# One layer of a hybrid attention and retention backbone on eight cores: other slots for the x tiles' norm, transposes and modulation, and the context's values behind the first block's keys

### Which function is being tuned?

```python
# per layer; DEPTH = 1, D_MODEL 1024, BATCH 8, SEQ 4096, CTX_LEN 256
hx = _modulate(_rmsnorm(x, norm1_g[l]), sh1, sc1)
hc = _modulate(_rmsnorm(ctx, norm1_g[l]), csh1, csc1)
(xq, xk, xv, xrq, xrk, xrv, xrg, xga, xgb) = jnp.split(hx @ w_in[l], IN_OFFSETS, axis=-1)
(cq, ck, cv, crq, crk, crv, crg, cga, cgb) = jnp.split(hc @ w_in[l], IN_OFFSETS, axis=-1)
...
# each query: softmax over its 8 x 16 neighbourhood (with bias) and all 256 context keys
o_na = _na_latent(grid(xq), grid(xk), grid(xv), kc_na, vc_na, na_rpb[l])
...
# chunkwise recurrent retention, 2-D rotary q and k, both directions, from the context's states
o_ret_x, _, _ = _bi_retention(q_r, k_r, _heads(xrv, RET_HEADS), ret_log_decay_fwd[l], ret_log_decay_bwd[l], s_f, s_b)
o_ret = _ret_output(o_ret_x, xrg)
x = x + g1 * _merge(o_na, o_ret, xga, xgb, w_proj_na[l], w_proj_ret[l], w_out[l])
hx2 = _modulate(_rmsnorm(x, norm2_g[l]), sh2, sc2)
x = x + g2 * _conv_ffn(hx2, w_up[l], conv_w[l], conv_b[l], w_down[l])
return _rmsnorm(x, final_norm_g)
```

### Which lines change?

For the blocks from the third on, an x tile's transposes and modulation move from the fifth of its seven slots (in the middle of a query tile's attention) to the first of them (between two query tiles). One transpose of rotary queries and keys in four goes one slot earlier. The scaling on ScalarE is now issued one slot ahead of the transposes instead of two, the squares seven slots ahead instead of four, and GpSimd's mean and power five instead of four. At the start the order of the groups changes: the four key groups of the first block come ahead of the two groups of the context's values.

```diff
--- before.py
+++ after.py
@@ -501,7 +501,7 @@
                 + [("q", n, c) for c in range(4)]
                 + [(kind, n, t) for t in range(4 * n, 4 * n + 4) for kind in ("rq", "rk", "r0", "r1")])
 
-    groups = ([("k", 8, c) for c in range(4)] + [("v", 8, 32), ("v", 8, 33)] + [("k", 0, c) for c in range(4)]
+    groups = ([("k", 8, c) for c in range(4)] + [("k", 0, c) for c in range(4)] + [("v", 8, 32), ("v", 8, 33)]
               + [("v", 0, t) for t in range(4)] + [(kind, 8, t) for t in (32, 33) for kind in ("rk", "r0", "r1")]
               + [("q", 0, c) for c in range(4)] + [(kind, 0, t) for t in range(4) for kind in ("rq", "rk", "r0", "r1")])
     for n_ in range(1, 8):
@@ -546,9 +546,9 @@
     x_at, q_at, o_at = {}, {}, {}
     for m in range(3, 34):
         n_, i_ = divmod(m - 2, 4)
-        x_at[i_ if n_ == 0 else 25 + 4 * i_ if n_ == 1 else slot0(n_ - 1) + 7 * i_ + 4] = m
+        x_at[i_ if n_ == 0 else 25 + 4 * i_ if n_ == 1 else slot0(n_ - 1) + 7 * i_] = m
     for t in range(32):
-        q_at[slot0(t // 4) + (17, 21, 26, 29)[t % 4]] = t
+        q_at[slot0(t // 4) + (17, 20, 26, 29)[t % 4]] = t
     for s_, qt in end_of_qt.items():
         o_at[s_ + 3 if qt < 31 else s_ + 1] = qt
     x_slot = {m: s for s, m in x_at.items()}
@@ -850,12 +850,14 @@
                 act1_oT(w, o_at[s])
             if s - 1 in s_at and s_at[s - 1] % 2 == 1:
                 act1_sf(w, s_at[s - 1] // 2)
-            if s + 2 in x_at:
+            if s < 2:
                 act1_xn(w, x_at[s + 2])
+            if s + 1 in x_at and x_at[s + 1] >= 6:
+                act1_xn(w, x_at[s + 1])
             if s == 0:
                 act1_sq(w, 5)
-            if s + 4 in x_at:
-                act1_sq(w, x_at[s + 4])
+            if s + 7 in x_at:
+                act1_sq(w, x_at[s + 7])
             if s >= NS:
                 act1_join(w, s - NS)
 
@@ -1333,8 +1335,8 @@
                 pool1_join(w, s - NS)
             if s + 1 in s_at and s_at[s + 1] % 2 == 0:
                 pool1_kzf(w, s_at[s + 1] // 2)
-            if s + 4 in x_at:
-                pool1_rs(w, x_at[s + 4])
+            if s + 5 in x_at:
+                pool1_rs(w, x_at[s + 5])
 
     def C2(name):
         o, n = COFF2[name]
```

### What does the profiler show before the change?

The page is one execution under the profiler, slowest core; times in us unless marked ns, Lnnn a source line. Parts: engine busy times, 40 slices in busy tenths (PEclk is TensorE's granted clock), DMA queues, the critical chain, the costliest instruction groups (busy, mean ns, idle before and its releaser), DMA issues.

```text
span 2447.8 us, 49359 instructions; the slowest of 8 cores (2394.7 to 2447.8 us)
## 1 busy us (share of the span) xinstructions
PE 2313.7 (95%) x15770; PEld 1307.7 (53%) x15770; DVE 1418.4 (58%) x2943; ACT 1079.7 (44%) x1656; POOL 988.0 (40%) x1582
## 2 busy tenths in 40 slices
PE   6998989898967999999999998999999999999998
PEld 2444445444545777777777774444444444444443
DVE  1367766776664455555555547667777445554452
ACT  3356656665664333333333325555555223432241
POOL 1133322332124655655555543534434334433433
PEclk9999999999987999999999999899999999999999
DMA  9988667776559343344334252993251322233113
GB/s 253 219 176 182 156 161 178 182 169 145 141 147 282 104 136 109 103 137 124 110 114 123 89 177 82 159 141 83 42 122 52 110 62 83 76 110 110 52 59 95
DMA packets 292652, 315.31 MB, mean 129 GB/s; under 512 B 112992, under 2 KB 242032, under 8 KB 290928
## 3 DMA queue, kind: packets, MB, share of 16 engines
q1 hardware_dynamic: 266816, 275.97, 39.6%
q0 software_dynamic: 25584, 36.18, 11.0%
HBM read 246.75 MB, written 114.57 MB: 148 GB/s over the span
## 4 chain that ended last, share of the span: by engine, by line
PE 81%; DVE 5%; DMA 5%; issue 4%; ACT 3%; SPq 1%; POOL 1%; DVEq 0%; ACTq 0%; POOLq 0%
PE psum_all L2020 25%; PE psum_all L2051 12%; PE psum_all L1580 9%; PE psum_all L932 7%; PE psum_all L1593 5%; PE psum_all L1643 4%; PE psum_all L1602 4%; PE psum_all L923 3%; PE psum_all L1589 2%; DVE t_hx L1102 2%; DMA t_h2b<-hx2T 2%; DVE t_T L1186 1%; PE psum_all L1014 1%; PE psum_all L466 1%; DMA t_war<-w_ada 1%
## 5 line engine op out<-in xcount | busy, mean ns | idle before, releaser
L2020 PE MATMUL psum_all<-t_h2b,t_wu 128*128 128x512 bf16 x2816 | 651.8, 397 | 2.4 <-DMA t_h2b<-hx2T 2.4
L2020 PEld LDWEIGHTS psum_all<-t_h2b,t_wu 128*128 128x128 bf16 x2816 | 285.2, 101 | 366.3 <-issue 135.1
L2072 ACT ACTIVATE t_ct<-psum_all,t_cv 128x512 f32<-128x512 f32 x352 | 273.1, 779 | 277.8 <-PE psum_all L2020 273.9
L2118 DVE SCALAR_TENSOR_TENSOR t_ct<-psum_all,t_cv,t_ct 128x512 f32<-128x512 f32 x352 | 261.5, 748 | 156.9 <-ACT t_ct L2072 155.7
L932 PE MATMUL psum_all<-t_w,t_hx 128*128 128x512 bf16 x1344 | 319.6, 382 | 19.8 <-DVE t_hx L1102 9.8
L1580 PE MATMUL psum_all<-t_hx,t_wg 128*128 128x256 bf16 x2048 | 251.2, 277 | 0.2 <-DVE t_m L1805 0.2
L2125 DVE SCALAR_TENSOR_TENSOR t_ct<-psum_all,t_cv,t_ct 128x512 f32<-128x512 f32 x352 | 246.4, 742 | 0.0
L1580 PEld LDWEIGHTS psum_all<-t_hx,t_wg 128*128 128x128 bf16 x2048 | 202.1, 99 | 32.2 <-issue 0.5
L1702 ACT ACTIVATE t_th<-psum_all 128x512 f32<-128x512 f32 x128 | 76.5, 597 | 302.1 <-PE psum_all L1580 302.1
L932 PEld LDWEIGHTS psum_all<-t_w,t_hx 128*128 128x128 bf16 x1344 | 120.8, 98 | 156.4 <-issue 28.6
L1805 DVE SCALAR_TENSOR_TENSOR t_m<-t_th,psum_all 128x512 f32<-128x512 f32 x128 | 87.8, 686 | 178.3 <-PE psum_all L1593 178.0
(11 more groups left out here) (168 smaller groups left out, 3580.2 us busy)
## 6 DMA issues: line engine op xcount, KB each, us to landing
t_xt<-x SPq DMA_DIRECT2D x61, 512.0 KB, 5.5
t_war<-w_ada SPq DMA_DIRECT2D x128, 128.0 KB, 4.1
x<-t_x SPq DMA_DIRECT2D x32, 512.0 KB, 3.9
t_h2b<-hx2T SPq DMA_DIRECT2D x16, 1024.0 KB, 11.1
t_x1b<-x SPq DMA_DIRECT2D x32, 512.0 KB, 5.5
y<-t_x SPq DMA_DIRECT2D x32, 512.0 KB, 3.6
t_hTlo<-hT_lo SPq DMA_DIRECT2D x8, 1408.0 KB, 9.8
vr<-t_vrs SPq DMA_DIRECT2D x34, 256.0 KB, 4.8
```

The costliest lines, as they stand in the source:

```text
L2020: i = w.e.matmul(banks[RB[(N2 + u) % 6]][:, 0:FB], wu[:, k, part * 1408 + fp * 128:part * 1408 + (fp + 1) * 128], h2b_r[q % 2][:, k, :], s ...
L2072: w.e.activation(ct_all[:, F % 3, part, 0:FB], banks[RB[(N2 + u) % 6]][:, 0:FB], AF.Identity, scale=cw[:, fch, 2:3], bias=cbias[:, fch:fch ...
L2118: w.e.scalar_tensor_tensor(ct[:, 1:FB + 1], pu[:, 0:FB], cw[:, fch, 1:2], ct[:, 1:FB + 1], ALU.mult, ALU.add).then_inc(S5["v_c1"].sem, 1)
```

### How fast was the old version?

| quantity | value |
|---|---|
| times of three executions | 2803.73, 2793.27, 2429.04 us (median 2793.27) |
| profiled execution, its own time | 2449.68 us |
| its span, on the slowest core | 2447.8 us |
| spans of the eight cores | 2394.7 to 2447.8 us |
| busy: PE, DVE, ACT, POOL | 2313.7, 1418.4, 1079.7, 988.0 us |
| 200 to 400 us: PE, DVE, ACT busy, granted clock | 177.79, 146.25, 120.33 us, 1.00 |
| 400 to 600 us: PE, DVE, ACT busy, granted clock | 178.01, 136.71, 120.39 us, 0.97 |
| 600 to 800 us: PE, DVE, ACT busy, granted clock | 160.15, 122.54, 109.85 us, 0.89 |

### What happened to the run time?

Run time went down by 0.77%.

The kernel with the change takes 2415.24 us (median of 7 executions) against 2434.95 us before (median of 7). The ratio is 0.9923, with a 95% interval of 0.9896 to 0.995, so it is faster by 0.8%, or 19 us. In some executions of either kernel, the profiled one of before among them, one die runs at a lower clock and takes up to 2803.73 us; the ratios here leave those out, and the medians without them are 2414.6 and 2429.3 us, 15 us apart. The profiled execution of the kernel with the change took 2419.29 us.

The account below looks back on a forecast made before the run. TensorE was taken to bound the first stage, up to about 703 us. From 2429.04 us, 17 us gained by the slots less 4 us of costs made 13 us net, so 2416 us, range 2382 to 2446.

Parts of the forecast that it names:

- Slots, the mechanism: Attention slots: VectorE's 2.66 us modulation delays a bias addition, so ScalarE sits idle 3.26 us before its exponentials; new slots separate them.
- Slots, what else was freed: TensorE's waits from 120 to 700 us: those for t_vrs (8.7 us) and the single 7.1 us would stay.
- Slots, the size: First stage, 120 to 700 us: about half of 33.7 us of TensorE waits comes back, 17 us.
- Early squares: Second block: earlier squares ask for x tiles soon after their loads, costing 1 us.
- Order of the first groups: Prologue: with the first block's keys ahead of the context's values, TensorE stands about 3 us during the fifth x tile's modulation.

### Why was the prediction near in its sum and wrong in several steps?

**The sum.** Forecast were 2416 us and a gain of 13 us: 17 us from new slots for the transposes and modulation of the x tiles, less 3 us for a stand of TensorE at the start and 1 us for x tiles squared too early. Measured were 2415.24 us and a gain of 19 us (12 to 25). The nearness is partly luck: the slots gave less than forecast, and a new order of the first groups of projections, which was to cost, gave some.

**The main cause** of the gain is the new slots, and a second one adds to it: the new order keeps the load of the bias table out of the way of the last projection weights. With the new slots alone the kernel is 0.42% faster (10 us), with the new order alone 0.26% (6 us), with both 0.77% (19 us). The kernel before against itself came out at 0.17%, so the second gain stands little above the spread.

**Slots, the mechanism: right.** The prediction said that VectorE had the modulation of an x tile and a bias addition of the attention in one slot, and that ScalarE's exponentials and behind them TensorE paid for it. Averaged over the cores, TensorE's waits for exponentials fell from 16.5 to 2.3 us and for modulated tiles from 10.7 to 7.8.

**Slots, what else was freed: missed.** The prediction said that waits for the read-outs of values and retention values on ScalarE (7.1 and 8.7 us) would stay. They went too: all waits for these read-outs, 19.6 us, fell to 2.0. A likely reason is that the square and scaling of an x tile had been ScalarE work among its exponentials, and the read-outs stood behind the same work; it was not tried apart.

**Slots, the size: too large.** The forecast was 17 us; measured were 10 with the old order, and 12 between the kernels with the new order. New waits came for the old ones. VectorE also adds up columns of the adaLN modulation from pieces of w_ada, loaded through three buffers, and it stood for those loads 14.0 us before and 32.2 us after, mean of the cores. What stands behind such a piece in VectorE's program waits as well: on the slowest core VectorE stood 10.4 us for one piece up to 566.8 us of the span, and TensorE 9.3 us for a bias addition behind it. TensorE's waits for bias additions rose from 2.0 to 12.7 us, for the w_ada sums from 0.3 to 6.3. The prediction did name the sums, as work that stays on VectorE, but counted them as busy time and not as a wait for a load.

How much a block can give back where that load is not late is seen in the block of attention from the output of the 21st query tile to that of the 25th. These are the rows of core 0, before and then after (length, busy us of PE, PEld, DVE, ACT, POOL, granted clock, DMA share, GB/s):

```profile
571.40:651.10 79.70, 72.20 (x738) 39.88 (x737) 57.85 (x138) 47.69 (x79) 20.85 (x30) 1.00 0.65 150
```

```profile
573.60:647.20 73.60, 71.09 (x730) 39.27 (x728) 55.57 (x130) 46.02 (x76) 19.94 (x28) 1.00 0.67 156
```

The kernel before takes 79.7 us and the new one 73.6, and VectorE does not wait for w_ada there. The mean of the cores is 79.7 and 73.9 us. The four blocks ahead of it gained about 1 us each (mean of the cores 81.1, 78.1, 79.0, 86.6 us before, 79.8, 77.5, 78.1, 85.4 after), and the block ahead of those nothing (78.2 and 78.4). In the first three of these four, over all cores of four profiles with the new slots, a block took 0.8 to 1.1 us longer for each us that VectorE waited for w_ada, and the line through them ends at 72 to 73 us for no wait. So the waits for w_ada go with most of what the slots did not give.

Why the pieces came late stays open. Three quarters of the new waits (23.9 of 32.2 us, against 6.8 of 14.0 before) were for pieces that took over 8 us from issue to landing. SyncE, which issues them, also stood 116.8 us for scaled x tiles where it stood 52.6 (mean of the cores), and the change has ScalarE scale a tile one slot later. So it may be the change's own timing of the scaling, and not only a freer VectorE, that brought these waits; no kernel without the loads, or with the old time of the scaling, was run.

**Early squares: too small.** 1 us was allowed for squares that ask for x tiles soon after their load. TensorE now waits 4.6 us (mean of the cores) for scaled tiles of the second block, where it waited for none. The row on ScalarE, of the slowest core:

```profile
135.56 1.06 ACT L744 ACTIVATE t_xn<-t_xt 128x1024 bf16<-128x1024 f32 x1 [3.63 <-DMA t_xt<-x]
```

**Order of the first groups: the cost right, the sign of the whole wrong.** In the new order the keys of the first block come ahead of the values of the context. The prediction said that TensorE would stand about 3 us at these keys. It stands 3.39 us on the slowest core and 3.17 us on others, and the lower clock behind it, which the prediction left out, adds about 1.7 us (the keys' matmuls take 8.75 us on core 0, where cores 0 to 3 took 7.07 before). With the bias table's load late in both, the new order came out 4 us slower (0.9959 against 0.9944 of the time before; the intervals overlap). The step that failed is that nothing else would follow from this. A later start of the slots also moves the bias table's load, by about 4 us, to where the last projection weights have mostly landed. Before, five of eight cores waited 2.4 to 10.0 us for those weights, after none did; and the slowest core is what counts. Moving only that load on the kernel before shows that it makes these waits: issued at 104 to 109 us instead of some 93 to 96, the kernel took 0.9944 of the time before; issued at 69 to 72 us, 0.9995, with waits of 6.6 to 13.4 us on every core. So the most likely account is that the order gains 6 us by delaying something that was asked for too soon; the late load alone gives 13 us. Argued and not run is the last link, the new order with the table's load put back to where the weights wait.

The Trainium skill, DMA: Bandwidth & Descriptors, section "Queues, rings and completion order", states that each DMA engine goes round robin between the queue rows it has work for, a packet at a time. The weights here go through the software queue and the table through the hardware queue, and the traces agree in so far as a table issued later takes its share from weights issued earlier, 10 us of their landing; the turns of the packets were not looked at.

**Why it could be missed.** The page is that of core 7, which did not wait for weights at all, so all that the prediction read of the start was free of the wait of five other cores. Core 7 was the slowest of that profile at a granted clock of 0.962, against 0.980 to 0.986 on cores 0 to 3, and not by a wait of its own. The other cores' waits at the start would have shown it.

### What carries over to other kernels?

Read the waits of several cores, not of the profiled one alone: a wait that comes and goes with a few microseconds of issue time can sit on some cores only (here five of eight), and taking it away was worth up to 13 us in the time of the slowest. When a change shifts an early stage, list the DMA issues whose time hangs on it and ask what they will share the engines with; moving one load by some 10 us here gave 13 us, and the new order of the work 6. When work is spread to relieve an engine that runs in program order, look for what that engine will then wait for, and for what the engine that issues its loads will wait for: here VectorE's waits for a load through three buffers rose from 14.0 to 32.2 us, while the slots gave 10 us instead of 17.

### What did the runs show of the hardware?

A load of 3328 KB issued on one queue behind 1 MB pieces already under way on another did not queue up behind them: with the table issued at 70 us the last piece landed 91.2 us after its issue, with the table at 106 us, 81.2 (core 0). The table itself took 28.5 us to land when it was issued at 70 us, and 17.0 us when it was issued at 93.6 us (core 1 of the kernel before). On another chip the last weights landed 75 to 77 us after their issue in the kernel with the whole change and the table asked for two slots earlier (issued at 95 to 101 us), against 77 to 81 us for the whole change on the first (table at 97 to 101 us), and none of the 16 cores traced there, in two kernels, waited for them. Chips may differ in whether the collision shows at all.

Behind TensorE's stands of 2.89 and 3.39 us at the start, with 1.6 us of work between them, the granted clock was 0.66 for a stretch of 5 us, with 17 matmuls in place of 25, so TensorE was for part of it at the lower level, 1.2 GHz. The kernel before has one stand of 2.9 us there, and cores 0 to 3 stayed at 1.00 behind it. The Trainium skill, TensorE: Matmul & The Clock Gate, Part 1, says that the throttled state is the default one and activity releases it; the rows agree, as the clock is back at 1.00 after 75 us of the span without another stand.
